# Differential attention: where the latent blocks of the output projection, and their evictions, stand among scores, values and turning

## The chip, the cores and the metric

One core of one Trainium2 chip runs the whole program. The metric is the device time of one execution in microseconds (us), lower is better. Times of the kernel before are 1991.34, 1994.26 and 1995.42 us; the median is 1994.26.

## The reference

Two layers of an encoder are computed for a prompt of 512 rows and a sample group of 32 rows (with a cache of 512 keys) that share their weights; the kernel holds both as 544 columns (R). Layer 0 projects its input, runs differential attention (branch A) and latent attention (branch B) with 8 heads each, multiplies both outputs by a gate and projects them out. Layer 1 is a pooling mixer. What matters here is branch A and the output projection:

```python
logits = jnp.einsum('bqhnd,bkhnd->bnhqk', qb, k) * DIFF_SCALE
p = _masked_softmax(logits, qc, k_chunk)
w = p[:, 0] - lam * p[:, 1]
return jnp.einsum('bhqk,bkhe->bqhe', w.astype(v.dtype), v)
...
o_a = _rmsnorm(o_a, g_subln, SUBLN_EPS) * (1.0 - lam_init)
...
o = jnp.concatenate([o_a.reshape(b, s, W_A), o_b.reshape(b, s, W_B)], axis=-1) * jax.nn.silu(gate)
return o @ w_out, new_rows
```

Each head of branch A has two score maps (n = 0, 1) of 64 features; the second map, scaled by -lam, is added to the first. The mask lets a query read keys of its own and earlier chunks of 64 rows.

## The kernel before

Everything is written out by hand: one instruction stream for each engine, each in order, with semaphores between them. TensorE (PE) multiplies, ScalarE (ACT) does exponentials, evictions and the upper halves of split numbers, VectorE (DVE) does maxima, reciprocals and the lower halves, GpSimd (POOL) adds finished half tiles to x, SyncE (SP) starts most transfers. Products of full precision are made of three products of rounded halves (hi x hi, lo x hi, hi x lo).

When the differential attention begins, the gated outputs of the latent heads (B, rows 8 to 15 of h_hi and h_lo) are done. Their share of the output projection is independent of branch A, so it is computed inside the loop of branch A: 16 output tiles (n), each a sum over 8 latent heads. `latent_half(n, ks)` issues the products of some heads of tile n; `chunk_of` cuts a tile into blocks of 3, 3 and 2 heads, 6 matmuls of 128x272 for a head. All these tiles use one pair of PSUM banks (6 and 7). `evict_half(n)` on ACT waits for the finished tile (mm_done), scales it by the gate of the conditioning in three instructions, writes y_half and frees the banks (acc_free); the first block of tile n+1 waits for that. POOL then adds y_half to x.

The loop has steps w = 0 to 39 on PE, ACT and DVE alike. Unit w has the scores of one block of 128 queries: units 0 to 7 of a period of nine are blocks 0, 1, 2, 3 of one head and 3, 2, 1, 0 of the next (128 to 512 keys), unit 8 holds the sample queries of both heads. A step runs stages of several units:

- PE: scores of unit w into two bank pairs in turn (they wait for the exponentials of unit w-2); the products of the sample values, the transposes of a head's values (`d_values_in`) and the values of a head (`d_values`) at the steps where they fall due; the transposes of the probabilities of unit w-3 (`d_turn`), which wait for them to be normed and for a bank.
- ACT: exponentials of unit w (L1487, L1480 for a sample unit) after the maximum; the upper half of transposed values (L1494); the second map of unit w-1 times its factor (L1502); the upper half of the turned probabilities of unit w-3 (L1509); the split of the next head's q and k (L1438, L1439); the copy of a head's output (L1517); then a store and the upper half of the next tile's weights (L1445).
- DVE: the maximum of unit w (L1968, L1964) and its negative (L1969), the lower half of transposed values, the reciprocals of unit w-1, the normed probabilities of unit w-2 (L1995), the lower half of the turned ones of unit w-3 (L2016), the splits and, every third step, the lower half of a tile's weights (L1952).

The probabilities pxd stand in three buffers (w % 3). ACT therefore waits before the exponentials of unit w until unit w-3 is turned, except where that buffer's last user was turned long ago:

```python
if w >= 3 and w % 9 != 2:
    act.wait_ge(df_tr, w - 2)
```

Of the kernel before, what the change touches and what calls it, by code (L numbers as in the profile page):

```python
# [78 lines left out]
def turn_of(g):  # L79

    return g // 2 - (G_KPE // 2 - 1)
# [21 lines left out]
def program(nc, xT, cT, cB, w_ada_pe, w_ada_dve, bada, gnorm, w_kpe, w_z, w_gate, w_out, w_pin, w_grp, w_pout,  # L103
# [9 lines left out]
    with keep:  # L113
# [313 lines left out]
        def d_unit(w):  # L427

            t, k = divmod(w, 9)
            return (2 * t, None) if k == 8 else (2 * t + unit(k)[0], unit(k)[1])  # L430

        def d_last(h):

            return 9 * (h // 2) + 4 * (h % 2) + 3

        def v_step(h):

            return 9 * (h // 2) + 5 * (h % 2)
# [12 lines left out]
        def job_bank(kind, n):  # L451

            return 4 + d_jobs.index((kind, n)) % 2
# [12 lines left out]
        chunk_of = ((0, 1, 2), (3, 4, 5), (6, 7))  # L467
        IN_STEPS = 13
# [284 lines left out]
        def _(pe):  # L753
            def small(out, lhsT, rhs, start, stop):
                return pe.matmul(out, lhsT, rhs, start=start, stop=stop)  # L755
# [267 lines left out]
            def d_scores(w):  # L1023
                h, i = d_unit(w)
                if w >= 2:
                    pe.wait_ge(df_exp, w - 1)
                if w == 1:
                    pe.wait_ge(df_vs_ev, 1)
                if i is None:
                    pe.wait_ge(kc_in, 16 * (h // 2 + 1))  # L1030
                    pe.wait_ge(new_in, 32)
                    for s in range(2):
                        for e in range(2):
                            r, es = 32 * (2 * s + e), slice(DQK * e, DQK * e + DQK)
                            b, q = 2 * (w % 2), qds[es, h + s, :]
                            small(PS[r:r + 32, b, 0:HALF], q, kcs[es, s, 0:HALF], True, True)
                            small(PS[r:r + 32, b + 1, 0:PAST - HALF], q, kcs[es, s, HALF:PAST], True, True)
                            m = small(PS[r:r + 32, b + 1, PAST - HALF:HALF], q, kds[es, h + s, :], True, True)
                    m.then_inc(df_score, 1)
                    return  # L1040
                s, n, qs = h % 2, P * (i + 1), slice(P * i, P * i + P)
                pe.wait_ge(df_lo, 2 * h + 2)
                for x3, (q, k) in enumerate(((qd_hi, kd_hi), (qd_lo, kd_hi), (qd_hi, kd_lo))):
                    for e in range(2):
                        es = slice(DQK * e, DQK * e + DQK)
                        small(PS[:, 2 * (w % 2) + e, 0:n], q[es, s, qs], k[es, s, 0:n], x3 == 0, False)
                for e in range(2):
                    es = slice(DQK * e, DQK * e + DQK)
                    m = small(PS[:, 2 * (w % 2) + e, n - DQK:n], maskq_t[es], maskk_t[es], False, True)
                m.then_inc(df_score, 1)  # L1050
# [65 lines left out]
            def latent_half(n, ks):  # L1116

                g = G_OUT + n
                if 0 in ks:
                    pe.wait_ge(split_ready, g - G_KPE + 2)  # L1120
                    pe.wait_ge(acc_free[(g - 1) % 2], turn_of(g + 1))
                for k in ks:
                    m = half_products(6, g, k, HEADS + k, k == 0, k == HEADS - 1)
                if HEADS - 1 in ks:
                    m.then_inc(mm_done, 1)

            for w in range(D_UNITS + DLAG + 1):
                if w < D_UNITS:
                    d_scores(w)
                if w > DLAG and (w - DLAG - 1) % 9 == 8:  # L1130
                    d_sample_values((w - DLAG - 1) // 9)
                for h in range(HEADS):
                    if w == v_step(h):
                        d_values_in(h)
                for h in range(HEADS):
                    if w == d_last(h) + DLAG + 1:
                        d_values(h)
                if DLAG <= w < D_UNITS + DLAG:
                    d_turn(w - DLAG)
                if w < 3 * IN_STEPS:  # L1140
                    latent_half(w // 3, chunk_of[w % 3])

            latent_half(13, range(HEADS))
            pe.wait_ge(df_od, HEADS)
# [115 lines left out]
        def _(act):  # L1260
# [191 lines left out]
            def evict_half(n):  # L1452

                g = G_OUT + n
                act.wait_ge(mm_done, g + 1)
                if n >= 2:
                    act.wait_ge(x1_added, n - 1)
                for bank, cols, r, c in parts(R):
                    ins = act.activation(y_half[n % 2][:, r], PS[:, 6 + bank, cols], ACT.Identity,
                                         scale=mod[:, c, 2 * KT + n:2 * KT + n + 1])  # L1460
                ins.then_inc(acc_free[g % 2], 1)
# [7 lines left out]
            half_hi(G_OUT + 1)  # L1469
            split_hi(1)  # L1470
            for w in range(D_UNITS + DLAG + 1):
                if w % 3 == 0 and w:
                    evict_half(w // 3 - 1)
                if w < D_UNITS:
                    h, i = d_unit(w)
                    act.wait_ge(df_max, w + 1)
                    if i is None:
                        if w >= 9:
                            act.wait_ge(df_tr, w - 8)
                        act.activation(rows(pxds[:]), PS[:, 2 * (w % 2):2 * (w % 2) + 2, 0:HALF], ACT.Exp, bias=std[:, w, 1:2],  # L1480
                                       scale=DIFF_SCALE, accum_out=std[:, w, 2:3]).then_inc(df_exp, 1)
                    else:
                        n = P * (i + 1)
                        if w >= 3 and w % 9 != 2:
                            act.wait_ge(df_tr, w - 2)
                        for e in range(2):
                            ins = act.activation(pxd[:, w % 3, e, 0:n], PS[:, 2 * (w % 2) + e, 0:n], ACT.Exp,  # L1487
                                                 bias=std[:, w, 2 + e:3 + e], scale=DIFF_SCALE,
                                                 accum_out=std[:, w, 4 + e:5 + e])
                        ins.then_inc(df_exp, 1)  # L1490
                for h in range(HEADS):
                    if w == v_step(h):
                        act.wait_ge(df_vt, h + 1)
                        act.activation(vr_hi[:, h % 2].rearrange("p j e -> p (j e)"), PS[:, job_bank("v", h), :],  # L1494
                                       ACT.Copy).then_inc(df_v_hi, 1)
                if 1 <= w <= D_UNITS:
                    v = w - 1
                    h, i = d_unit(v)
                    act.wait_ge(df_rcp, v + 1)
                    if i is not None:  # L1500
                        n = P * (i + 1)
                        act.activation(pxd[:, v % 3, 1, 0:n], pxd[:, v % 3, 1, 0:n], ACT.Copy,  # L1502
                                       scale=std[:, v, 0:1]).then_inc(df_p2, 1)
                if DLAG <= w < D_UNITS + DLAG:
                    v = w - DLAG
                    h, i = d_unit(v)
                    if i is not None:
                        act.wait_ge(df_tr, v + 1)
                        act.activation(ptd_hi[:, h % 2, 0:i + 1, P * i:P * i + P],  # L1509
                                       PS[:, job_bank("t", v), 0:P * (i + 1)].rearrange("p (j q) -> p j q", q=P),  # L1510
                                       ACT.Copy).then_inc(df_p_hi, 1)
                for h in range(HEADS):
                    if w == d_last(h) + 2 and h + 2 < HEADS:
                        split_hi(h + 2)
                    if w == d_last(h) + DLAG + 1:
                        act.wait_ge(df_pv, h + 1)
                        act.activation(od[:, h, 0:NP], PS[:, job_bank("o", h), :], ACT.Copy).then_inc(df_od, 1)  # L1517
                if w > DLAG and (w - DLAG - 1) % 9 == 8:
                    t = (w - DLAG - 1) // 9
                    act.wait_ge(dfs_pv, t + 1)  # L1520
                    act.activation(od[:, 2 * t:2 * t + 2, NP:R], PS[:, job_bank("s", t), 0:2 * NS].rearrange("p (h r) -> p h r", h=2),
                                   ACT.Copy).then_inc(dfs_od, 1)
                if w % 3 == 1 and w > 3:
                    store_half(w // 3 - 1)
                if w % 3 == 0 and w and w // 3 + 1 <= IN_STEPS:
                    half_hi(G_OUT + w // 3 + 1)
# [784 lines left out]
```

## Time and profile before

| what | value |
|---|---|
| time, median of 3 runs | 1994.26 us (1991.34 to 1995.42) |
| the profiled execution's own time | 1991.38 us |
| its span, first to last instruction | 1989.6 us |
| mean granted TensorE clock | 0.963 |
| PE busy | 1853.3 us, 93% of the span |
| DVE busy | 1219.0 us, 61% |
| ACT busy | 444.0 us, 22% |
| POOL busy | 115.0 us, 6% |
| loop of branch A in the trace | from about 961 to 1168 us |

### The profile page before, as it was taken

What the parts mean: (1) busy time and instruction counts of PE and PEld (TensorE: products, weight loads), DVE (VectorE), ACT (ScalarE), POOL (GpSimd) and SP (SyncE); (2) the same over time, 40 slices, a digit from 0 to 9 for tenths busy, and PEclk for the clock granted to TensorE, in tenths of its full rate; (3) what the DMA queues carried; (4) which work ended last, traced back from release to release, by engine and by line L of the source; (5) the groups of instructions that cost most, each with busy time, mean ns of one, the idle gap of its engine ahead of it and who ended that gap; (6) DMA issues with size and microseconds to landing.
All of it is one profiled execution on the core that took longest, in us unless ns stands there. A gap on an engine that the chain in (4) does not pass through costs nothing.

```text
span 1989.6 us, 32892 instructions
## 1 busy us (share of the span) xinstructions
PE 1853.3 (93%) x13278; PEld 1711.5 (86%) x13278; DVE 1219.0 (61%) x1610; ACT 444.0 (22%) x937; POOL 115.0 (6%) x87
## 2 busy tenths in 40 slices
PE   5989999999999999997888899979999999999996
PEld 2249999999999987776777778969999999899995
DVE  4967766667977665453455544378788444574445
ACT  3120000000011113231455443442111111221111
POOL 1000000000600000000000011210000000001110
PEclk9989999999999999998799998979999999999998
DMA  9935555556555431205333245224554333552222
GB/s 389 427 140 195 205 204 203 191 191 230 216 206 204 171 128 59 70 16 166 102 119 119 87 155 183 87 106 170 212 192 170 110 120 112 183 172 85 84 84 90
DMA packets 88300, 316.10 MB, mean 159 GB/s; under 512 B 12200, under 2 KB 24664, under 8 KB 62512
## 3 DMA queue, kind: packets, MB, share of 16 engines
q1 hardware_dynamic: 66400, 237.70, 32.7%
q10 hardware_dynamic: 21200, 76.48, 10.7%
q0 software_dynamic: 640, 1.10, 0.2%
q8 instruction: 40, 0.66, 0.1%
q14 instruction: 20, 0.16, 0.0%
HBM read 282.56 MB, written 32.69 MB: 158 GB/s over the span
## 4 chain that ended last, share of the span: by engine, by line
PE 80%; DVE 11%; ACT 4%; DMA 2%; issue 1%; POOL 0%; SPq 0%; DVEq 0%; ACTq 0%; POOLq 0%
PE banks L755 80%; DVE banks L1732 2%; DMA w_adr<-in_w_ada_dve 2%; ACT pxd L1487 1%; DVE std L1968 1%; DVE x L2182 1%; DVE x L1755 1%; DVE w_lo L1690 1%; DVE h_lo L404 1%; DVE pt_lo L1902 0%; ACT px L1405 0%; DVE w_hi L1952 0%; DVE rstd L1669 0%; ACT pt_hi L1411 0%; DMA w_raw<-in_w_out 0%
## 5 line engine op out<-in xcount | busy, mean ns | idle before, releaser
L755 PE MATMUL banks<-h_hi,w_hi 128*128 128x272 f32 x3968 | 832.7, 294 | 39.7 <-DVE h_lo L1708 9.0
L755 PE MATMUL banks<-h_lo,w_hi 128*128 128x272 f32 x3712 | 780.9, 291 | 0.0
L755 PE MATMUL banks<-h_hi,w_lo 128*128 128x272 f32 x3456 | 725.9, 290 | 0.0
L755 PEld LDWEIGHTS banks<-h_hi,w_hi 128*128 128x128 f32 x3968 | 634.8, 193 | 47.7 <-issue 33.1
L755 PEld LDWEIGHTS banks<-h_lo,w_hi 128*128 128x128 f32 x3712 | 595.8, 192 | 0.0
L755 PEld LDWEIGHTS banks<-h_hi,w_lo 128*128 128x128 f32 x3456 | 547.0, 191 | 0.0
L1732 DVE CUSTOM_DVE_ANT_0 banks<-w_adr,cond_b 128x2048 f32<-128x2048 f32 x140 | 326.0, 2329 | 15.7 <-DMA w_adr<-in_w_ada_dve 13.3
L1689 DVE CAST w_hi<-w_raw 128x2048 fp32r<-128x2048 f32 x100 | 124.4, 1244 | 268.3 <-PE banks L755 266.2
L1690 DVE TENSOR_TENSOR w_lo<-w_raw,w_hi 128x2048 fp32r<-128x2048 f32 x100 | 247.9, 2479 | 3.4
L1339 ACT ACTIVATE stage<-banks 128x544 f32<-128x544 f32 x46 | 28.9, 628 | 497.1 <-PE banks L755 497.1
L2060 DVE TENSOR_TENSOR x<-x,stage 128x544 f32 (+1 forms) x30 | 22.5, 749 | 152.9 <-ACT stage L1569 152.9
L733 POOL TENSOR_TENSOR ssq<-ssq,stage 128x544 f32<-128x544 f32 x30 | 47.8, 1592 | 700.7 <-ACT stage L1267 700.7
L755 PE MATMUL banks<-w_more,cond_t 128*2 128x512 f32 x128 | 59.7, 614 | 18.1 <-DMA w_more<-in_w_ada_pe 16.1
L1569 ACT ACTIVATE stage<-banks,mod 128x272 f32<-128x272 f32 (+2 forms) x90 | 30.4, 409 | 177.9 <-PE banks L755 177.9
L755 PEld LDWEIGHTS banks<-w_more,cond_t 128*2 128x2 f32 x128 | 10.2, 86 | 61.8 <-issue 55.5
L1599 ACT ACT_TABLE_LOAD x15 | 19.2, 1283 | 144.0 <-DVE lam_in L2113 144.0
L1487 ACT ACTIVATE pxd<-banks,std 128x128 f32<-128x128 f32 (+3 forms) x64 | 33.1, 523 | 65.0 <-DVE std L1969 41.1
L2016 DVE TENSOR_TENSOR ptd_lo<-banks,ptd_hi 128x128 fp32r<-128x128 f32 (+3 forms) x32 | 15.7, 492 | 43.3 <-ACT ptd_hi L1509 43.3
L1902 DVE TENSOR_TENSOR pt_lo<-banks,pt_hi 128x128 fp32r<-128x128 f32 (+3 forms) x32 | 15.7, 491 | 33.1 <-ACT pt_hi L1411 33.1
L1445 ACT ACTIVATE w_hi<-w_raw 128x1024 fp32r<-128x1024 f32 x32 | 33.9, 1061 | 9.0 <-DMA w_raw<-in_w_out 9.0
L755 PE MATMUL banks<-cq,wq 128*128 128x272 f32 x128 | 32.6, 412 | 3.5 <-DVE qn_lo L1838 2.8
L1968 DVE TENSOR_REDUCE std<-banks 128x2 f32<-128x256 f32 (+3 forms) x32 | 26.2, 819 | 14.4 <-PE banks L755 14.4
(319 smaller groups left out, 1641.3 us busy)
## 6 DMA issues: line engine op xcount, KB each, us to landing
w_adr<-in_w_ada_dve ACTq DMA_DIRECT2D x46, 1024.0 KB, 5.1
w_raw<-in_w_z SPq DMA_DIRECT2D x32, 1024.0 KB, 6.9
w_raw<-in_w_pin SPq DMA_DIRECT2D x32, 1024.0 KB, 5.5
w_adr<-in_w_ada_dve SPq DMA_DIRECT2D x24, 1024.0 KB, 5.7
w_more<-in_w_ada_pe SPq DMA_DIRECT2D x16, 1024.0 KB, 14.3
w_raw<-in_w_gate SPq DMA_DIRECT2D x16, 1024.0 KB, 6.6
w_raw<-in_w_out SPq DMA_DIRECT2D x32, 512.0 KB, 3.9
w_raw<-in_w_pout SPq DMA_DIRECT2D x16, 1024.0 KB, 4.8
```

The lines of the kernel that those rows point to most:

```text
L404: ins = eng.scalar_tensor_tensor(out=h_lo[:, k, r], in0=x[:, k, r], scalar=mod[:, c, k:k + 1], in1=h_hi[:, k, r].bitcast(F32), op0=ALU.add ...
L733: pool.tensor_tensor(ssq[:], ssq[:], stage[:, s], ALU.add).then_inc(sq_added, 1)
L755: return pe.matmul(out, lhsT, rhs, start=start, stop=stop)
L1339: act.activation(rows(stage[:, s]), acc[slot], func).then_inc(acc_free[slot], 1)
L1445: act.activation(half_slots(g)[0], w_raw[:, g % 2, 0:D // 2], ACT.Copy).then_inc(w_upper, 1)
L1487: ins = act.activation(pxd[:, w % 3, e, 0:n], PS[:, 2 * (w % 2) + e, 0:n], ACT.Exp, bias=std[:, w, 2 + e:3 + e], scale=DIFF_SCALE, accum_o ...
L1569: ins = act.activation(stage[:, s, r], PS[:, 2 * slot + bank, cols], ACT.Identity, scale=mod[:, c, bass.ds(2 * t + (gate_tile + s), 1)])
L1689: vchain(dve, dve.tensor_copy(w_hi[:, slot], w_raw[:, slot]))
L1690: dve.tensor_tensor(w_lo[:, slot], w_raw[:, slot], w_hi[:, slot].bitcast(F32), ALU.subtract).then_inc(split_ready, 1)
L1732: ins = dve.tensor_tensor_reduce(ada_junk, src, cond_b[:, c, :], 1.0, 0.0, ALU.mult, ALU.add, ada_acc[:, c:c + 1])
L1968: vchain(dve, dve.tensor_reduce(std[:, w, 0:2], PS[:, b:b + 2, 0:n], AX.X, ALU.max))
L2060: dve.tensor_tensor(at(x, t2 + k), at(x, t2 + k), stage[:, slot], ALU.add).then_inc(x_new, 1)
```

## The change

On PE, the latent block of step w is issued right behind the scores of unit w, ahead of the sample values, the values and the turning of unit w-3; before, it was the last work of the step. On ACT, the eviction of tile n is issued in step 3n+2, behind the exponentials of that step's unit and the scaling of the second map, ahead of the turned probabilities; before, it was the first work of step 3n+3. The last block of tile n is that of step 3n+2. No instruction is added or taken away.

```diff
@@ -1127,6 +1127,8 @@
             for w in range(D_UNITS + DLAG + 1):
                 if w < D_UNITS:
                     d_scores(w)
+                if w < 3 * IN_STEPS:
+                    latent_half(w // 3, chunk_of[w % 3])
                 if w > DLAG and (w - DLAG - 1) % 9 == 8:
                     d_sample_values((w - DLAG - 1) // 9)
                 for h in range(HEADS):
@@ -1137,8 +1139,6 @@
                         d_values(h)
                 if DLAG <= w < D_UNITS + DLAG:
                     d_turn(w - DLAG)
-                if w < 3 * IN_STEPS:
-                    latent_half(w // 3, chunk_of[w % 3])
 
             latent_half(13, range(HEADS))
             pe.wait_ge(df_od, HEADS)
@@ -1469,8 +1469,6 @@
             half_hi(G_OUT + 1)
             split_hi(1)
             for w in range(D_UNITS + DLAG + 1):
-                if w % 3 == 0 and w:
-                    evict_half(w // 3 - 1)
                 if w < D_UNITS:
                     h, i = d_unit(w)
                     act.wait_ge(df_max, w + 1)
@@ -1501,6 +1499,8 @@
                         n = P * (i + 1)
                         act.activation(pxd[:, v % 3, 1, 0:n], pxd[:, v % 3, 1, 0:n], ACT.Copy,
                                        scale=std[:, v, 0:1]).then_inc(df_p2, 1)
+                if w % 3 == 2:
+                    evict_half(w // 3)
                 if DLAG <= w < D_UNITS + DLAG:
                     v = w - DLAG
                     h, i = d_unit(v)
```

## Rows read from the trace of the kernel before

**Rows 1.** The page's first part: busy us, share of the span, instructions of each engine.
```profile
PE 1853.3 (93%) x13278; PEld 1711.5 (86%) x13278; DVE 1219.0 (61%) x1610; ACT 444.0 (22%) x937; POOL 115.0 (6%) x87
```

**Rows 2.** Stretches: length, busy (count) of PE, PEld, DVE, ACT, POOL, PE's clock, DMA, GB/s.
```profile
994.74:1043.68 48.94, 40.70 (x310) 35.58 (x309) 28.55 (x67) 26.53 (x72) 4.03 (x3) 0.95 0.37 121
1043.68:1094.82 51.14, 42.90 (x311) 37.67 (x311) 28.29 (x66) 26.06 (x72) 4.03 (x3) 0.90 0.35 116
1094.82:1144.57 49.75, 42.53 (x312) 37.40 (x311) 27.05 (x64) 24.62 (x70) 4.03 (x3) 0.91 0.27 87
1144.57:1167.60 23.03, 21.49 (x171) 19.64 (x170) 9.93 (x25) 8.18 (x22) 2.26 (x2) 1.00 0.42 141
```

**Rows 3.** Timeline of PE, third period, instructions behind a wait: start, us, [idle <-releaser].
```profile
1063.24 0.50 PE L755 MATMUL banks<-ptd_hi,vr_hi 128*128 128x512 f32 x1 [1.12 <-DVE ptd_lo L2016]
...
1067.59 0.28 PE L1081 MATMUL banks<-id_t,pxds 128*32 128x128 f32 x1 [1.76 <-ACT od L1517]
...
1087.96 0.66 PE L1084 MATMUL banks<-id_t,pxd 128*128 128x128 f32 x4 [2.95 <-DVE pxd L1995]
1090.47 0.79 PE L755 MATMUL banks<-h_hi,w_hi 128*128 128x272 f32 x2 [1.85 <-ACT rstd L1459]
```

**Rows 4.** Timeline of PE: turn 13, block 16, scores 17, 18, values-in, sample values, turn 18.
```profile
1046.87 0.62 PE L1084 MATMUL banks<-id_t,pxd 128*128 128x128 f32 x4
1047.25 0.50 PE L755 MATMUL banks<-h_hi,w_hi 128*128 128x272 f32 x2
...
1049.67 1.13 PE L755 MATMUL banks<-kcs,qds 64*32 64x272 f32 x6
...
1054.15 0.33 PE L755 MATMUL banks<-kd_hi,qd_hi 64*128 64x128 f32 x2
...
1054.68 0.66 PE L1069 MATMUL banks<-id_t,vd 128*128 128x128 f32 x4
...
1070.26 1.08 PE L755 MATMUL banks<-ptds,vcs 128*128 128x32 f32 x8
...
1073.17 0.47 PE L1084 MATMUL banks<-id_t,pxd 128*128 128x128 f32 x1
```

**Rows 5.** Timeline of ACT, third period: exponentials, od's copy, turned halves, an eviction.
```profile
1047.59 0.37 ACT L1487 ACTIVATE pxd<-banks,std 128x128 f32<-128x128 f32 x1 [3.90 <-PE banks L1084]
...
1053.23 0.71 ACT L1480 ACTIVATE pxds<-banks,std 128x544 f32<-128x544 f32 x1 [3.46 <-DVE std L1965]
...
1054.22 0.48 ACT L1509 ACTIVATE ptd_hi<-banks 128x384 fp32r<-128x384 f32 x1
...
1055.95 0.37 ACT L1487 ACTIVATE pxd<-banks,std 128x128 f32<-128x128 f32 x1 [0.34 <-PE banks L1084]
...
1066.95 0.59 ACT L1517 ACTIVATE od<-banks 128x512 f32<-128x512 f32 x1
...
1073.74 0.69 ACT L1487 ACTIVATE pxd<-banks,std 128x512 f32<-128x512 f32 x1 [3.30 <-PE banks L1084]
...
1079.46 0.69 ACT L1487 ACTIVATE pxd<-banks,std 128x512 f32<-128x512 f32 x1 [2.54 <-DVE std L1969]
...
1087.91 0.47 ACT L1509 ACTIVATE ptd_hi<-banks 128x384 fp32r<-128x384 f32 x1
...
1089.32 1.00 ACT L1459 ACTIVATE rstd<-banks,mod 128x272 f32<-128x272 f32 x3
```

**Rows 6.** Timeline of DVE: a weight half, a maximum, a turned half, a maximum.
```profile
1049.92 1.22 DVE L1952 TENSOR_TENSOR w_hi<-w_raw,w_hi 128x1024 fp32r<-128x1024 f32 x1
...
1052.28 0.72 DVE L1964 TENSOR_REDUCE std<-banks 128x1 f32<-128x544 f32 x1 [1.14 <-PE banks L755]
...
1075.89 0.29 DVE L2016 TENSOR_TENSOR ptd_lo<-banks,ptd_hi 128x128 fp32r<-128x128 f32 x1 [3.25 <-ACT ptd_hi L1509]
...
1077.99 1.23 DVE L1968 TENSOR_REDUCE std<-banks 128x2 f32<-128x1024 f32 x1 [1.81 <-PE banks L755]
```

**Rows 7.** A stretch inside the latent block of unit 24, columns as in rows 2.
```profile
1091.00:1096.00 5.00, 5.00 (x27) 4.68 (x26) 2.63 (x6) 2.95 (x7) 0.82 (x1) 0.50 0.00 0
```

## The prediction

> **What bounds the kernel now.** I read the page's busy shares first: PE is busy 93% of the span, so a step that makes PE wait is paid in full [rows 1]. The stretches by window come next: in the differential attention loop PE is busy only 41 to 43 us of each period of nine units (two heads and one sample unit), and a period takes 49 to 51 us [rows 2]. So PE is not the limit there. Three periods stand whole between unit 7 and unit 34, followed by a tail of 23.03 us. The timeline of PE in the third period (units 16 to 24) then shows where the 8 us go: four waits, 1.12 us before the values of head 3, 1.76 us at the last transpose of sample unit 17, 2.95 us at the turn of unit 21 and 1.85 us at the latent block of unit 24 [rows 3]. The first, second and third end on VectorE or ScalarE (DVE, ACT), the fourth on an eviction by ACT. The bound is a chain that runs through all three engines.
>
> I write S(w) for the scores of unit w, exp(w) for their exponentials on ACT, T(w) for the transposes ("turning") of unit w, L(w) for the latent block that follows step w, E(n) for the eviction of latent tile n, V(h) for the values of head h. The code gives one rule that decides most of what follows: pxd has three buffers, so exp(w) waits until T(w-3) has read its buffer. Not held by it are the sample units (w%9 = 8) and the unit three places behind a sample unit (w%9 = 2).
>
> **The change on PE.** Before, a step is S(w), values, T(w-3), L(w); after, it is S(w), L(w), values, T(w-3). No instruction is added or removed, no DMA moves, and SP's and POOL's queues keep their order. A block of three heads is 2.42 us (L(16), 1047.25 to 1049.67) [rows 4], one of two heads two thirds of that, an estimate of 1.61. Everything ACT does behind a turn now comes one block later after the scores of the same step. **The change on ACT.** E(n) goes from the front of step 3n+3 into step 3n+2, behind exp and the scaling of the second map, ahead of the turned probabilities. It waits there for the block issued in that same step. Queued behind it on ACT are the turned probabilities, the q and k splits, od's eviction and the upper weight half; VectorE's lower halves wait for those.
>
> I walk the third period in order, with durations of its own rows.
>
> (A) S(16) to S(18), 10.47 us before [rows 2, 4]. The same blocks lie between, in another order: 0.
>
> (B) S(18) to exp(18), 1.80 us before (1054.15 to 1055.95) [rows 4, 5]. After: T(13) is now the last work of step 16. exp(16) starts 0.72 behind T(13)'s start, as before (1046.87, 1047.59) [rows 4, 5]; VectorE is through its lower weight half 3.55 us after that (to 1051.14) [rows 6], at 4.27. The maximum of unit 17 takes 0.95 up to exp(17) (1052.28 to 1053.23), exp(17) and the scaling 0.99 (to 1054.22) [rows 5, 6], so E(5) starts at 6.21. From an eviction's start to the block that waits for it is 1.15 (1089.32 to 1090.47) [rows 3, 5]: L(18) starts at 7.36. S(18) however starts at 0.38 + 4.48 = 4.86: T(13) 0.38, then S(17), T(14) and L(17), in either order the 4.48 from 1049.67 to 1054.15 [rows 4]. So L(18) starts 2.50 us behind S(18)'s start, about 2 of them idle; before, this eviction had been hidden. Then the block, 2.42, and values-in with T(15) and the wake of ACT, 1.27 (1054.68 to 1055.95) [rows 4, 5]. exp(18) comes 6.19 us after S(18) starts: **+4.4 us**.
>
> (C) exp(18) to V(3), 7.29 us (1055.95 to 1063.24) [rows 3, 5]. PE waited 1.12 at its end, so this stretch is the chain of ACT and VectorE; none of its instructions is moved: 0. PE waits longer there, since L(18) no longer lies inside.
>
> (D) V(3) to exp(22), 16.22 us before (1063.24 to 1079.46) [rows 3, 5]. After: od's eviction starts 3.71 behind V(3), plus 1.00 for E(6) ahead of it [rows 3, 5], so 4.71; 0.64 later the last transpose [rows 3, 5], 5.35; S(21) 1.06 (2.67 from that transpose to the sample values, less the block of 1.61 that stood there) [rows 3, 4]; L(21) 2.42; the sample values 2.91 (1070.26 to 1073.17) [rows 4]; T(18) to exp(21) 0.57 [rows 4, 5]: 12.31. From exp(21) to the end of the lower half 2.44 (1073.74 to 1076.18), from the next maximum to exp(22) 1.47 (1077.99 to 1079.46) [rows 5, 6]: 16.22. **0.** The wait of 1.76 grows to about 3, and what pays for it is that S(22) is out before VectorE wants it.
>
> (E) exp(22) to S(25), 15.36 us before (1079.46 to 1094.82) [rows 2, 5]. The scaling of unit 22 ends 8.45 behind exp(22) (1087.91); E(7) now starts here and not 1.41 later, behind a turned half and the q and k splits [rows 5]. L(24) starts at 9.60 instead of 11.01, takes its 4.35 (1090.47 to 1094.82) [rows 2, 3], and T(21), 0.38 and somewhat more at the lower clock, comes behind it: 14.4 to 14.5, **-0.9 us**. The 2.95 that T(21) waited for is not covered by L(24), since L(24) must wait for E(7), and E(7) stands behind the same scaling that T(21) was late by. Two waits become one of 4 to 6 us.
>
> A period: 4.4 + 0 - 0.9 = +3.5. Three of them: +10.5. The first ran at a higher clock (0.95 against 0.90) and 2.2 us shorter [rows 2], so part of the time that D wins back was not lost there; I add 1.4 of the 2.2: +11.9. Units before 7 show both B and E once, with nothing late when the loop begins: I take 0, between -0.9 and +4.4. The tail [rows 2] repeats B's wait at block 36 without a score behind it, and loses block 38 as cover between od's eviction and the last sample values; bounded by 0 and 4.4, I take +2, nearer to the cover lost (at most one block of 1.61) than to a whole B. **Sum: +13.9** on the profiled run of 1991.38 (span 1989.6), so 2005.3. The median of the three runs stands 2.9 above the profiled run: 2008.2, which I round to 2008.
>
> E(n) was hidden at L(18) and L(21) before, by values-in and the sample values; with that cover gone L(18) pays the 2 us of B, while L(21) stays covered, E(6) being done ahead of the last transpose. Bounds: with E(5) hidden B falls to 2.4 and the sum to +3.6 (three periods at 1.5, -0.9 for the start), 1998. At the other end each further fall of the granted clock costs what it cost L(24): it ran at 0.50, its 1.2 GHz level, after two waits of 4.8 us in all, and took 4.35 against 2.42 [rows 2 to 4, 7]: 1.9 us.
>
> The Trainium skill (Perfetto Trace Analysis, Optimization Strategy) says to find what blocks the gap on the contended engine and to make that dependency start sooner. This speaks for the change: the block's wait ends on an eviction, and the change moves evictions up the queue. It is the second rival below.
>
> **Rivals.**
> 1. *The clock falls more often.* PE's waits grow from 8 us a period to about 13, in pieces of 2, 2, 3 and 4 to 6 us. One further fall per period is 3 x 1.9 = 5.8, two are 11.6: 2014 to 2020. Against it: the first period, with the same waits in its order of work, kept a clock of 0.95 [rows 2]. The Trainium skill (TensorE: Matmul & The Clock Gate, HAM oscillation) holds that idle gaps bring the throttle back and that the cost returns with each; the row of L(24) agrees [rows 7], and by that rule this rival would be the result.
> 2. *Faster: the block becomes the cover.* PE has a block to run while T waits for its probabilities, and evictions start sooner. Place: unit 24 and its three like. Price: the 0.9 of E and 2.42 of the 2.95 at T(21), 3.3 at four places, 13 in all: 1981. It decides from the point at which E(n) ends before the scores of unit 3n+3 do. By B and E it ends 2 us and more behind them; hence a small chance.
> 3. *Nothing measurable.* exp(18)'s delay of 4.4 is taken up in C: that needs 3.5 us of slack in a chain at whose end PE waited. 1990 to 1998.
>
> **How the numbers follow.** About 0.2%, 4 us, is what a measurement of this kernel can tell from no change. My sum: 0.52 (2000 to 2013). Rival 1: 0.25. Rival 2: 0.11. Rival 3: 0.12. So faster 0.11, same 0.12, slower 0.77. The range 1998 to 2020 reaches from the bound with E(5) hidden to two more falls of the clock per period, and leaves out about 2 in 10, below it above all.
>
> **What would show it.** Right: exp(18) some 6 us behind S(18) and waiting for T(15); a wait of PE for E(5) at L(18); about 3 us at the last sample transpose; T(21) without a wait and one long wait for E(7) ahead of L(24); a period of about 54 us. B is wrong if L(18) follows S(18) at once, E if the wait ahead of L(24) ends before the scaling of unit 22. The whole is wrong if a period is 50 us or less.

## The result, and the profile of the kernel after

The changed kernel takes 2014.74 us (median of 4 runs, 2013.85 to 2016.89) against 1992.80 of the kernel before (4 runs, 1989.02 to 1995.42): a ratio of 1.0109, 95% interval 1.0088 to 1.0129. It is slower by 21.9 us. The forecast was 2008, range 1998 to 2020.

The profiled execution of after took 2013.85 us (span 2012.1), 22.5 more than that of before. The page's first line, of after; it answers to [rows 1]:

```profile
PE 1860.7 (92%) x13278; PEld 1718.4 (85%) x13278; DVE 1214.7 (60%) x1610; ACT 444.3 (22%) x937; POOL 115.1 (6%) x87
```

The instructions are the same in number, and PE is busy 7.4 us longer with them. For the rest the loop of branch A is cut at the scores of units 0, 7, 16, 25 and 34 and at the first product behind the loop that reads sel_col (columns as in [rows 2]). First the two stretches of before that [rows 2] does not have, and its whole loop:

```profile
960.84:994.74 33.90, 27.79 (x190) 24.52 (x190) 22.18 (x44) 20.73 (x55) 2.70 (x2) 0.81 0.45 145
...
1144.57:1175.34 30.77, 29.23 (x218) 27.24 (x217) 12.63 (x28) 10.44 (x26) 2.69 (x2) 0.94 0.48 164
...
960.84:1175.34 214.50, 183.14 (x1332) 162.41 (x1332) 118.70 (x267) 108.39 (x291) 17.48 (x13) 0.91 0.37 122
```

The same cuts in after:

```profile
959.70:994.13 34.43, 26.82 (x189) 23.97 (x190) 21.33 (x43) 18.41 (x48) 2.71 (x2) 0.82 0.44 143
994.13:1050.25 56.12, 44.16 (x310) 38.68 (x309) 27.58 (x67) 25.98 (x71) 4.06 (x3) 0.88 0.32 106
1050.25:1104.98 54.73, 42.74 (x310) 37.40 (x309) 27.50 (x66) 25.98 (x71) 4.06 (x3) 0.91 0.33 108
1104.98:1161.40 56.42, 44.69 (x310) 39.48 (x309) 25.81 (x64) 24.95 (x69) 4.04 (x3) 0.84 0.24 77
1161.40:1197.77 36.37, 32.73 (x219) 30.36 (x218) 12.54 (x28) 13.02 (x32) 2.68 (x2) 0.86 0.42 138
...
959.70:1197.77 238.07, 191.15 (x1333) 169.89 (x1333) 114.77 (x267) 108.34 (x291) 17.54 (x13) 0.87 0.34 110
```

The loop is 23.57 us longer; what lies ahead of it is 1.14 shorter and what lies behind it the same (814.3). Length less PE's busy time is PE's idle time, and each stretch splits into the two:

| stretch | longer by | of it PE idle | of it PE busy with the same work |
|---|---|---|---|
| S(0) to S(7) | +0.53 | +1.50 | -0.97 |
| S(7) to S(16) | +7.18 | +3.72 | +3.46 |
| S(16) to S(25) | +3.59 | +3.75 | -0.16 |
| S(25) to S(34) | +6.67 | +4.51 | +2.16 |
| S(34) to the end | +5.60 | +2.10 | +3.50 |
| sum | +23.57 | +15.58 | +7.99 |

Two thirds are waits and one third is a lower granted clock: of PE's busy time in the loop, 35.9 us lie in stretches at 0.50 in before and 53.3 us in after. By the blocks of three heads in before (4.35 us at 0.50, 2.42 at 1.00) a share of 0.44 of such time is due to the lower level. This gives 7.7 us more, an estimate, against the 8.0 of the table. The waits of PE in the third period of after, which answer to [rows 3] (instructions behind a wait: start, us, [idle <-releaser]):

```profile
1062.58 0.49 PE L755 MATMUL banks<-h_hi,w_hi 128*128 128x272 f32 x2 [1.59 <-ACT rstd L1459]
1073.13 0.50 PE L755 MATMUL banks<-ptd_hi,vr_hi 128*128 128x512 f32 x1 [1.78 <-DVE ptd_lo L2016]
1078.39 0.39 PE L1081 MATMUL banks<-id_t,pxds 128*32 128x128 f32 x1 [2.68 <-ACT od L1517]
1093.12 0.52 PE L1084 MATMUL banks<-id_t,pxd 128*128 128x128 f32 x3 [0.40 <-DVE ptd_lo L2016]
1099.79 0.79 PE L755 MATMUL banks<-h_hi,w_hi 128*128 128x272 f32 x2 [5.54 <-ACT rstd L1459]
```

L(18) waits for E(5), the values wait longer, the last sample transpose waits longer behind od's copy. The two waits of 2.95 and 1.85 ahead of T(21) and L(24) have become one of 5.54 for E(7); the turn behind it no longer waits.

What makes the whole chain late stands in ACT's waits in the loop (line waited for: us in total, times, longest). Before:

```profile
ACT pxd L1487 <- DVE std L1969: 41.1, 22, 2.7
ACT pxd L1487 <- PE banks L1084: 23.9, 10, 3.9
```

and after:

```profile
ACT pxd L1485 <- PE banks L1084: 66.5, 16, 9.5
ACT pxd L1485 <- DVE std L1969: 27.7, 16, 2.7
```

The exponentials' wait for PE's transposes, that is for their buffer to be turned, went from 23.9 to 66.5 us.

### The profile page after: what moved, and what is told of

Its sections match the earlier page's. It is cut to its first block, busy times and chain, and to the rows that moved or that the text cites. A ratio compares the mean times of both kernels' runs of the same rounds, so it can differ in the third digit from the quotient of the medians.

```text
span 2012.1 us, 32892 instructions
## 1 busy us (share of the span) xinstructions
PE 1860.7 (92%) x13278; PEld 1718.4 (85%) x13278; DVE 1214.7 (60%) x1610; ACT 444.3 (22%) x937; POOL 115.1 (6%) x87
## 4 chain that ended last, share of the span: by engine, by line
PE 77%; DVE 12%; ACT 5%; DMA 3%; issue 2%; DVEq 0%; ACTq 0%; POOL 0%; SPq 0%; POOLq 0%
PE banks L755 76%; DVE banks L1732 2%; DMA w_adr<-in_w_ada_dve 2%; ACT pxd L1485 1%; DVE w_hi L1952 1%; DVE x L2182 1%; DVE x L1755 1%; DVE std L1968 1%; DMA d_raw<-pool_d_scratch 1%; DVE w_lo L1690 1%; DVE h_lo L404 1%; ACT px L1405 0%; DVE pt_lo L1902 0%; ACT pxd L1500 0%; DVE rstd L1669 0%
## 5 line engine op out<-in xcount | busy, mean ns | idle before, releaser
L2060 DVE TENSOR_TENSOR x<-x,stage 128x544 f32 (+1 forms) x30 | 22.5, 749 | 153.1 <-ACT stage L1569 153.1
L2016 DVE TENSOR_TENSOR ptd_lo<-banks,ptd_hi 128x128 fp32r<-128x128 f32 (+3 forms) x32 | 15.7, 492 | 74.5 <-ACT ptd_hi L1509 74.5
L1485 ACT ACTIVATE pxd<-banks,std 128x128 f32<-128x128 f32 (+3 forms) x64 | 33.2, 524 | 94.2 <-PE banks L1084 66.5
L1902 DVE TENSOR_TENSOR pt_lo<-banks,pt_hi 128x128 fp32r<-128x128 f32 (+3 forms) x32 | 15.7, 491 | 33.1 <-ACT pt_hi L1411 33.1
L755 PEld LDWEIGHTS banks<-cq,wq 128*128 128x128 f32 x128 | 23.8, 190 | 9.0 <-issue 4.5
```

Source lines behind the costliest of these rows:

```text
L2060: dve.tensor_tensor(at(x, t2 + k), at(x, t2 + k), stage[:, slot], ALU.add).then_inc(x_new, 1)
```

## The experiments

All runs were timed beside the kernel before on the same chip; its medians there were 1991.34 (the first four), 1991.03 (the next four) and 1991.33 (the last). "Against before" is the difference of the two medians.

### e1: the blocks alone

Only PE's half of the change; evictions stand as before.

```diff
@@ PE loop
                     d_scores(w)
+                if w < 3 * IN_STEPS:
+                    latent_half(w // 3, chunk_of[w % 3])
...
-                if w < 3 * IN_STEPS:
-                    latent_half(w // 3, chunk_of[w % 3])
```

> The latent blocks behind the scores on PE as in the change, the evictions on ACT where they were before (front of step 3n+3). Theory: the loss is in PE's order, since T(w-3) and with it exp(w) (three pxd buffers) come one block later; the eviction of tile 7 is back behind the splits (+1.4 us a period), of tile 5 behind a turned half (+0.4), but od's copy is ahead of the eviction of tile 6 again (-1.0). So 1 to 3 us slower than the change over all: 2014 to 2019, the last sample transpose waiting about 1.7 us and the block of unit 24 about 7 us. Rival: the loss comes from ACT waiting in step 3n+2 for its own block; then this kernel stands near the one before, 1993 to 1999.

Measured: 2020.83 us, ratio 1.0150 (1.0133 to 1.0167), 29.5 against before and slightly above the expectation. PE's waits in its third period:

```profile
1079.10 0.49 PE L755 MATMUL banks<-h_hi,w_hi 128*128 128x272 f32 x2 [1.97 <-ACT rstd L1459]
...
1095.54 0.28 PE L1081 MATMUL banks<-id_t,pxds 128*32 128x128 f32 x1 [1.77 <-ACT od L1517]
...
1119.99 0.79 PE L755 MATMUL banks<-h_hi,w_hi 128*128 128x272 f32 x2 [6.96 <-ACT rstd L1459]
```

The wait at L(24) is 6.96 instead of 5.54: 1.42 more, just what E(7) stands later on ACT. The wait at the last transpose is back at 1.77, so its growth in after belongs to the eviction ahead of od's copy. The blocks' move carries the whole loss, and the evictions' move wins some 7.6 of it back (the intervals of the two ratios lie 0.0004 apart).

### e2: the evictions alone

ACT's half, but for the evictions of steps with w % 9 = 2: there ACT would wait for a block that PE issues only behind the last sample transpose, which waits for od's copy behind that same eviction.

```diff
@@ ACT loop
-                if w % 3 == 0 and w:
+                if w % 9 == 3:
                     evict_half(w // 3 - 1)
...
+                if w % 3 == 2 and w % 9 != 2:
+                    evict_half(w // 3)
```

> PE's order as before; the evictions of tiles that end in steps w%9 = 5 and 8 moved into that step, ahead of the turned half, as in the change. Those of steps w%9 = 2 stay, since PE's last sample transpose would wait for od's copy, od's copy for the eviction and the eviction for a block behind that transpose. Theory: the eviction of tile 7 comes 1.4 us earlier and the block of unit 24 with it, that of tile 5 delays the turned half by about 1.2 us on the chain to the values: about 0 in sum, 1988 to 1997. Rival: ACT waiting for the block of its own step holds up the turned half and everything behind it; then it carries the most of the loss, 2003 or more.

Measured: 1990.96 us, ratio 0.9999 (0.9990 to 1.0009). As expected. The wait of 1.85 at L(24) is gone, and a new one stands at T(15), behind the eviction that now delays the turned half:

```profile
1057.46 0.41 PE L1084 MATMUL banks<-id_t,pxd 128*128 128x128 f32 x2 [1.06 <-DVE ptd_lo L2018]
...
1090.03 1.11 PE L1084 MATMUL banks<-id_t,pxd 128*128 128x128 f32 x4 [2.95 <-DVE pxd L1997]
```

An eviction that starts sooner is worth nothing here by itself.

### e3 and e5: a fourth buffer for the probabilities

If the loss comes from exp(w) waiting for T(w-3), which now stands behind a block, then a fourth pxd buffer (exp(w) waits for T(w-4)) takes it away; and it must be worth nothing in the old order. e3 is the changed kernel with it, e5 the kernel before with it.

```diff
+        pxd3 = sb("pxd3", [P, 2, NP], scope=dif)
...
+        def px_of(w, e, n0, n1):
+            return pxd3[:, e, n0:n1] if w % 4 == 3 else pxd[:, w % 4, e, n0:n1]
...
-                        if w >= 3 and w % 9 != 2:
-                            act.wait_ge(df_tr, w - 2)
+                        if w >= 4 and w % 9 != 3:
+                            act.wait_ge(df_tr, w - 3)
...
```

> The change with four pxd buffers instead of three: exp(w) waits for the turn of unit w-4, not w-3. All else is the change. Theory: the wait of exp(w) for T(w-3) behind the block is what lengthens a period; with it gone exp(16) and exp(21) start when their maxima are there, E(5) comes about 1.2 us earlier and exp(22) about 2 us: some 3 us a period, 2002 to 2009. The wait for E(7) ahead of the block of unit 24 stays at about 5.5 us. Rival: the waits of the blocks for evictions, and the clock behind them, are the whole loss; then it stays within 3 us of the change, 2012 to 2018.

> The kernel before with four pxd buffers; all else unchanged. Theory: where the turn stands ahead of the block, exp(w) reaches its buffer in time for the chain (ACT waits 21 us there in three periods, but the maxima behind it wait for PE), so a fourth buffer is worth little: 1986 to 1993, and the 17 us that it won for the changed kernel are the price of the wait that the change made. Rival: the ring of three buffers costs as much in PE's old order; then this kernel wins 10 us or more, 1982 or less, and says nothing of the change.

Measured: e3 1997.52 us, ratio 1.0033 (1.0019 to 1.0047), 6.2 against before: 15.7 of the 21.9 are gone, more than expected. e5 1990.00 us, ratio 0.9997 (0.9988 to 1.0007): nothing, as expected. PE's waits in e3's third period, and its whole loop:

```profile
1056.70 0.49 PE L760 MATMUL banks<-h_hi,w_hi 128*128 128x272 f32 x2 [0.57 <-ACT rstd L1464]
1066.28 0.50 PE L760 MATMUL banks<-ptd_hi,vr_hi 128*128 128x512 f32 x1 [0.80 <-DVE ptd_lo L2021]
1071.53 0.28 PE L1086 MATMUL banks<-id_t,pxds 128*32 128x128 f32 x1 [2.66 <-ACT od L1522]
1092.27 0.49 PE L760 MATMUL banks<-h_hi,w_hi 128*128 128x272 f32 x2 [3.87 <-ACT rstd L1464]
...
960.70:1181.84 221.14, 188.35 (x1333) 168.78 (x1333) 115.07 (x267) 109.82 (x291) 17.56 (x13) 0.88 0.36 118
```

Three of the four waits are shorter than in after; the one at the last transpose, which does not hang on the buffers, is not. PE's idle time in the loop is 32.8 us (after 46.9, before 31.4). No exponentials wait for PE's transposes in e3 (66.5 us in after); ACT waits 24.0 us for them at the turned halves instead. The buffers' wait is where nearly all of the added idle time came from.

### e4 and e7: the eviction of the fourth block's tile in ACT's idle gap

E(7) and its like start late in both kernels: before behind a turned half and two splits, after behind the scaling of the second map, which waits for VectorE. ACT has nothing to do just ahead of that scaling (1.08 us in before and in after). Here the evictions of steps with w % 9 = 5 stand behind the upper half of the transposed values, in e4 in the old order, in e7 in the changed one.

```diff
@@ e4, ACT loop
-                if w % 3 == 0 and w:
+                if w % 3 == 0 and w and w % 9 != 6:
                     evict_half(w // 3 - 1)
... behind the upper half vr_hi:
+                if w % 9 == 5:
+                    evict_half(w // 3)
```

> The kernel before with one edit: the evictions of tiles that end in steps w%9 = 5 (tiles 1, 4, 7, 10) stand behind the upper half of the values in that step, where ACT waits 1.08 us for VectorE, not at the front of the next step behind the splits. PE's order is that of before. Theory: the wait of the block at unit 24 (1.85 us) goes, the turn's 2.95 us stays; 2.1 us a period at four places, 1983 to 1988. Rival: the values of the next head then wait for their turned halves, and half of it is lost: 1988 to 1991, or nothing is won.

> The change with the evictions of tiles that end in steps w%9 = 5 behind the upper half of the values, where ACT waits for VectorE, and not behind the scaling of the second map. Theory (step E): the block of unit 24 waits for this eviction alone, so its wait of 5.55 us falls by the 1.7 us between the two places on ACT; four places: 2006 to 2010. Rival: the block then waits less, but the turn behind it waits for its probabilities instead; 2012 to 2016.

Measured: e4 1981.88 us, ratio 0.9963 (0.9952 to 0.9974): 9.5 faster than before, slightly better than expected. e7 2008.13 us, ratio 1.0089 (1.0072 to 1.0106): 17.1 against before, 4.8 better than the change, as expected, though the intervals of the two ratios overlap. PE's waits in e4's third period, and its loop:

```profile
1082.35 1.12 PE L1084 MATMUL banks<-id_t,pxd 128*128 128x128 f32 x4 [2.96 <-DVE pxd L1997]
...
959.72:1163.33 203.61, 176.80 (x1332) 157.17 (x1332) 115.26 (x267) 108.41 (x291) 19.55 (x13) 0.94 0.39 127
```

L(24) no longer waits; the wait at the turn of unit 21 stays (2.96, before 2.95). In e7 the wait ahead of L(24) is shorter, and the others are as in after:

```profile
1074.12 0.28 PE L1081 MATMUL banks<-id_t,pxds 128*32 128x128 f32 x1 [2.66 <-ACT od L1519]
...
1095.27 0.73 PE L755 MATMUL banks<-h_hi,w_hi 128*128 128x272 f32 x2 [3.74 <-ACT rstd L1459]
...
956.20:1188.57 232.37, 192.79 (x1332) 171.47 (x1332) 112.95 (x267) 108.18 (x291) 19.60 (x13) 0.87 0.34 111
```

So with three buffers the wait at L(24) goes with the place of E(7) on ACT: 6.96, 5.54 and 3.74 us for three places. The place is not all of it: in e3 E(7) stands where the change has it, and the wait is 3.87.

### e6: products of no use in the longest wait

To price the clock: 14 products of 128x272 stand ahead of the block at w % 9 = 6, into banks that the next scores overwrite. They add work that nothing reads.

```diff
                     d_scores(w)
+                if w % 9 == 6:
+                    pe.wait_ge(df_exp, w)
+                    for k in range(14):
+                        small(PS[:, 2 * ((w + 1) % 2), 0:HALF], h_hi[:, HEADS, 0:P], h_hi[:, HEADS, 0:HALF], True, True)
```

> The change with 14 products of 128x272 put on PE between the scores of units w%9 = 6 and their latent block, into the bank pair of the scores before, behind exp(w-1): work without use, about 1.8 us at full clock, inside the wait of 5.5 us for E(7). It measures the price of the lower clock behind that wait. If the filler keeps the clock up, the block of unit 24 takes 2.4 us instead of 3.7 to 4.3 and the time falls by 5 to 8 us, to 2007 to 2010. If the clock falls all the same, or the chain over ACT and VectorE makes up for it, 2013 to 2018.

Measured: 2011.39 us, ratio 1.0100 (1.0084 to 1.0117), 20.4 against before: 1.5 better than the change, with intervals that overlap. It does not price the clock, since the filling itself was caught by the fall. One of the two places shown kept its clock, and the other did not (stretches over the 14 products; in two further places they took 3.3 us):

```profile
1044.30:1046.33 2.03, 2.02 (x14) 1.80 (x14) 1.52 (x4) 0.95 (x2) 0.00 (x0) 1.00 0.91 290
1098.49:1102.03 3.54, 3.54 (x15) 3.50 (x16) 1.64 (x4) 2.46 (x7) 0.25 (x1) 0.50 0.96 323
```

The block behind the filling did run faster: 2.33 to 2.34 us in three of the four places and 3.45 in the fourth, where after has 3.66 to 4.22. From the scores of the unit there to the next scores the four places together became 6.2 us shorter. But the three stretches between them became 4.8 longer, nearly all of it in PE's busy time. One of them, S(16) to S(24), in after and in e6:

```profile
1050.25:1093.57 43.32, 36.87 (x280) 31.99 (x279) 20.34 (x52) 21.21 (x59) 2.70 (x2) 0.95 0.30 100
```

```profile
1050.45:1095.56 45.11, 38.47 (x280) 33.50 (x279) 21.70 (x57) 21.18 (x59) 2.70 (x2) 0.92 0.30 96
```

The lower clock that the block was spared came back on other work.

### e8 and e9: both cures

e8 is the kernel before with the fourth buffer and the eviction in the gap, e9 the changed kernel with both; their edits are those of e3, e4 and e7.

> The kernel before with the eviction of every third tile behind the upper half of the values and with four pxd buffers: both edits that shorten the chain without the change. Theory: the gain of the eviction alone (1982 in a run of its own) stays and the fourth buffer adds little: 1976 to 1984. Rival: with the wait of 1.85 gone, the exponentials' wait for a buffer has become the limit, and the fourth buffer is worth 5 us or more: below 1976.

> The change with four pxd buffers and with the evictions of tiles that end in steps w%9 = 5 behind the upper half of the values. If the two waits are independent prices, the gains add: 1997.5 with four buffers, less the 6.6 us that the eviction's place was worth: 1988 to 1994, about the kernel before. If four buffers had taken part of the wait for that eviction already (it fell from 5.55 to 3.85 us there), the place is worth less: 1994 to 1998.

Measured: e8 1980.83 us, ratio 0.9944 (0.9927 to 0.9960): as e4, so the buffer brings nothing to the old order here either. e9 1986.62 us (10 runs, 1978.19 to 1988.49), ratio 0.9967 (0.9952 to 0.9982): 4.7 faster than before, some 27 us faster than the change, and a little under the range expected. The two cures add up to 21.9 - 15.7 - 4.8 = +1.4 against before; some 6 us more were won, which is no more than the four intervals, of 3 to 4 us to either side each, leave open. The profiled execution of e9 took 1982.26 us, 4.4 less than the median, so its loop shows more of a gain than the median has:

```profile
1082.08 0.49 PE L760 MATMUL banks<-h_hi,w_hi 128*128 128x272 f32 x2 [2.81 <-ACT rstd L1464]
...
1082.08:1084.58 2.50, 2.50 (x20) 2.50 (x21) 1.99 (x4) 2.14 (x4) 1.88 (x1) 1.00 0.90 340
...
959.12:1166.32 207.20, 177.87 (x1332) 157.97 (x1332) 114.22 (x267) 109.34 (x291) 19.63 (x13) 0.94 0.39 126
```

The wait ahead of L(24) is 2.81 us, and the block behind it runs at full clock. PE is busy 177.9 us with the loop's work. No run has the moved order ahead of the old one: with the same two edits the old order takes 1980.83 us (e8), with one of them 1981.88 (e4). The loops of the profiled executions side by side, from the rows above (and the same row of the other two):

| kernel | loop | PE busy | PE idle |
|---|---|---|---|
| before | 214.5 | 183.1 | 31.4 |
| the change | 238.1 | 191.2 | 46.9 |
| e1, blocks alone | 245.2 | 195.2 | 50.0 |
| e2, evictions alone | 215.9 | 184.3 | 31.7 |
| e3, change + buffer | 221.1 | 188.4 | 32.8 |
| e7, change + eviction in gap | 232.4 | 192.8 | 39.6 |
| e9, change + both | 207.2 | 177.9 | 29.3 |
| e4, before + eviction in gap | 203.6 | 176.8 | 26.8 |

All have the same matmuls. The busy column spans 18 us and the idle column 23. The first is the clock: with 0.44 of the busy time at 0.50 taken off, each of the eight loops has 166.5 to 168.0 us. (e1's profiled execution is 12.5 us longer than its median; its loop begins 11.2 later than that of before, and is 30.7 longer, near the 29.5 of the medians. The loops of e5 and e8 take 215.1 and 208.9 us.)

## Why the prediction came out as it did

**The sign and the mechanism were right.** The walk through the third period, step by step (S(18) at 1060.40, exp(18) at 1065.82, V(3) at 1073.13, exp(22) at 1090.19, S(25) at 1104.98 in after):

| step | before | forecast | after |
|---|---|---|---|
| A, S(16) to S(18) | 10.47 | 10.47 | 10.15 |
| B, S(18) to exp(18) | 1.80 | 6.19 | 5.42 |
| C, exp(18) to V(3) | 7.29 | 7.29 | 7.31 |
| D, V(3) to exp(22) | 16.22 | 16.22 | 17.06 |
| E, exp(22) to S(25) | 15.36 | 14.46 | 14.79 |
| sum | 51.14 | 54.6 | 54.73 |

The rows of ACT on which this rests, exp(18), exp(21) and exp(22):

```profile
1065.82 0.37 ACT L1485 ACTIVATE pxd<-banks,std 128x128 f32<-128x128 f32 x1 [3.00 <-PE banks L1084]
...
1086.31 0.69 ACT L1485 ACTIVATE pxd<-banks,std 128x512 f32<-128x512 f32 x1 [7.98 <-PE banks L1084]
...
1090.19 0.69 ACT L1485 ACTIVATE pxd<-banks,std 128x512 f32<-128x512 f32 x1 [0.69 <-DVE std L1969]
```

B is the loss, as forecast: exp(18) (1065.82) waits for T(15), which waits behind L(18), which waits for E(5). Its size was 0.8 below the forecast: L(18) started 2.18 behind S(18), not 2.50, and exp(18) 3.24 behind L(18), not 3.69. C was nil, and with it rival 3 fell: the chain had no slack to take B up. That B's path runs through the ring of three buffers is shown by e3 and e5: a fourth buffer is worth 15.7 us in the changed order and nothing in the old one.

**D was missed by 0.8**, which by chance made up for B. Up to the last transpose it held (5.26 behind V(3), forecast 5.35; the wait 2.68, forecast about 3), and from exp(21) to exp(22) too (3.88, forecast 3.91). Between them it took 7.92 instead of 6.96, because those products ran at the lower level. I had taken their durations from before, where that place ran at 1.00; there the fall came 5 us later, at the end of the sample values and in L(21) (three stretches of before):

```profile
1067.59:1070.09 2.50, 2.50 (x19) 2.06 (x19) 1.09 (x4) 0.67 (x2) 0.00 (x0) 1.00 0.24 92
1067.59:1072.59 5.00, 5.00 (x39) 4.38 (x39) 3.23 (x9) 1.02 (x3) 1.33 (x1) 1.00 0.13 50
1072.59:1076.00 3.41, 3.41 (x16) 3.33 (x16) 0.16 (x2) 2.26 (x8) 0.00 (x0) 0.50 0.43 125
```

The same place in after, 2.50 us from the last transpose on:

```profile
1078.39:1080.89 2.50, 2.50 (x11) 1.60 (x12) 1.49 (x5) 0.00 (x0) 0.95 (x1) 0.50 0.01 2
```

All three periods of after show 0.50 there (from 1023.66, 1078.39 and 1133.08), all three of before 1.00. So the third period has about as much lower clock in after as in before (PE busy -0.16), but at another place. D left out the fall at the new place, ahead of exp(21). It did count the gain at the old one: there the slow L(21) had held S(22) back, and in after S(22) is out before VectorE wants it.

**E held**: one wait of 5.54 (forecast 4 to 6), T(21) without a wait for its normed probabilities, and rival 2 fell with it: the block did not become the cover, since its own eviction stood behind the same scaling. In e4 an earlier eviction pays, and it stands in a gap of ACT. The rule of the Trainium skill (Perfetto Trace Analysis, Optimization Strategy), to make the blocking dependency start sooner, was worth nothing in e2 and 9.5 us in e4.

**The sum was too small by 8.5 us on the profiled run (2005.3 against 2013.85), and the failed step is the term for the clock.** The idle part of the three periods came to 3.72 + 3.75 + 4.51 = 12.0 (forecast 10.5, and 11.9 with the 1.4 added to the first), the tail's to 2.1 (+2), the start's to 1.5 (0, bound 4.4): 15.6 against 13.9. That the three periods met 11.9 is partly luck: the 1.4 was put on the first, which had 3.72, and the last of them had 4.51 for 3.5. The sum put the clock at nothing and left it to rival 1, which gave 2014 to 2020 for one or two more falls per period. PE's busy time grew by 8.0 us, inside that rival's 5.8 to 11.6, though not by a like amount in each period: 3.5, -0.2 and 2.2, and 3.5 in the tail. By its time, 2014.74, the result is rival 1, which had 0.25, and not the sum's own 2000 to 2013, which had 0.52. I had given the rival 0.25 because the first period of before kept 0.95 with the same waits, and in after that period ran at 0.88. The 1.4 added there for time that was not lost before was reasoned from the clock and belongs to the same term. (On the medians the miss is 6.7, 2014.74 against 2008: that of after stands 0.9 above its profiled run, where 2.9 had been added.) The rule of the Trainium skill that idle gaps bring the throttle back at a cost each time (TensorE: Matmul & The Clock Gate, HAM oscillation) agrees with these rows in sign, and with the last transposes of before and after in all three periods (1.76 to 1.77 us of wait and 1.00, 2.68 and 0.50). The fall at 1072.59 in before, with PE busy for the 5.00 us ahead of it, shows that a place does not follow from the wait just before it.

What stays open is the clock's price by itself. It is read here from PE's busy time over unchanged instructions, since the run meant to isolate it (e6) did not keep the clock up over the whole loop.

## What to carry to other kernels

Work that waits for another engine does not belong ahead of the instruction that frees a ring's buffer: here a block of 2.42 us behind a wait of about 2 made the exponentials behind it 3.6 us later in the third period, and a fourth buffer gave back 15.7 of the 21.9 us. With all mended, the moved order (e9) was still not faster than the old one with the same edits (e8). Before moving independent work forward as filling, ask whether its own input (here its eviction) is done by then; if not, move that first, into a gap of its engine. And where moved work merges or lengthens waits, put the busy time at the lower clock into the sum itself: a third of this loss was that.

## What the runs showed of the hardware

The granted clock did not follow the length of a single wait. In e9 the same wait at the last transpose (2.66 and 2.67 us, same work around it) was followed by 1.00 in one period and by 0.50 in the next:

```profile
1017.62:1020.12 2.50, 2.50 (x19) 2.02 (x20) 2.15 (x5) 0.00 (x0) 0.94 (x1) 1.00 0.00 0
1064.01:1066.51 2.50, 2.50 (x11) 1.59 (x12) 1.49 (x5) 0.00 (x0) 0.94 (x1) 0.50 0.00 0
```

In e6 the 14 products ran at full clock in one place (2.03 us, after 2.27 of wait) and at half in another (3.54 us, after 2.26). And a fall can come with no wait just before it: in the third period of before it came at 1072.59, after 5.00 us in which PE was busy without a break. So a fall is not to be forecast place by place from the length of the last wait; e3 has an idle time near that of before (32.8 and 31.4 us) and yet 5.2 us more of busy time.
